# Biased sums moved to ScalarE, pairs of outputs ended one by one, and products in a wait, in a three-block transformer kernel

### Which function is being tuned?

```python
for i in range(DEPTH):                      # DEPTH = 2
    m = ...                                 # attention mixers
    x = _layer_norm(DN_ALPHA * x + m, ln1_g[i], ln1_b[i])
    x = _layer_norm(DN_ALPHA * x + _sq_relu_mlp(x, w_up[i], w_down[i]), ln2_g[i], ln2_b[i])
    gate = jax.nn.sigmoid(x @ ple_w_gate[i] + ple_b_gate[i])
    x = x + gate * (p[i] @ ple_w_proj[i])

def _sq_relu_mlp(x, w_up, w_down):
    return jnp.square(jax.nn.relu(x @ w_up)) @ w_down

# the third block, with u and h of its own
mkv = rms_norm(mem, norm_mem) @ w_mem_kv
h = h + rms_norm(merged @ w_out, norm_mix_post)
u = rms_norm(h, norm_ffn_pre)
gt, up = jnp.split(u @ w_ffn_gate_up, 2, axis=-1)
h = h + rms_norm((jax.nn.silu(gt) * up) @ w_ffn_down, norm_ffn_post)
```

### What does the change do?

It does four things. The eight biased sums X = ACC + bias of each layer norm move from GpSimd to ScalarE, in the MLP after the first half's hidden tiles, in the gate stage one ahead of each output's tanh. `lin_pair` ends its first output before it makes the last low products of the second. In the MLP's loop the maximum with zero of output k comes ahead of the low part of the weights of tile k+3. Ahead of `lin_quad` TensorE makes thirteen 128x512 products of weights, whose result is overwritten.

```diff
--- before.py
+++ after.py
@@ -781,9 +781,6 @@
             pool.wait_ge(sem["mn"], cnt.value("mn", key))
             for j in range(1, DT):
                 done(pool.tensor_tensor(ACC[:, j], ACC[:, j], MEAN, ALU.add), "cen", (key, j))
-            pool.wait_ge(sem["x_lo"], cnt.value("x_lo", (key, DT - 1)))
-            for j in range(DT):
-                done(pool.tensor_scalar(X[:, j], ACC[:, j], VEC[:, b + j:b + j + 1], None, ALU.add), "x_full", (key, j))
 
         def ln_dve(dve, key, g, b):
             dve.wait_ge(sem["mn"], cnt.value("mn", key))
@@ -1281,20 +1278,30 @@
                     if ms[e] >= 2:
                         evac_of(pe, ms[e] - 2)
                     pe.wait_ge(lo_done[slots[e][0]], slots[e][1] + 1)
-                for k in range(DT + 1):
-                    if k < DT:
-                        wait(pe, names[0], (key, k))
-                        for e in range(2):
-                            s = slots[e][0]
-                            pe.matmul(PB[ms[e] % 2][:], WH[:, s, k], rh[:, k], start=k == 0, stop=False)
-                            pe.matmul(PB[ms[e] % 2][:], WL[:, s, k], rh[:, k], start=False, stop=False)
+                def rounded(e, k):
+                    s = slots[e][0]
+                    pe.matmul(PB[ms[e] % 2][:], WH[:, s, k], rh[:, k], start=k == 0, stop=False)
+                    pe.matmul(PB[ms[e] % 2][:], WL[:, s, k], rh[:, k], start=False, stop=False)
+
+                def low(e, k):
+                    return pe.matmul(PB[ms[e] % 2][:], WH[:, slots[e][0], k], rl[:, k], start=False, stop=k == DT - 1)
+                for k in range(DT - 1):
+                    wait(pe, names[0], (key, k))
+                    for e in range(2):
+                        rounded(e, k)
                     if k:
                         wait(pe, names[1], (key, k - 1))
                         for e in range(2):
-                            s = slots[e][0]
-                            x = pe.matmul(PB[ms[e] % 2][:], WH[:, s, k - 1], rl[:, k - 1], start=False, stop=k == DT)
-                            if k == DT:
-                                x.then_inc(used[s], 1)
+                            low(e, k - 1)
+                wait(pe, names[0], (key, DT - 1))
+                wait(pe, names[1], (key, DT - 2))
+                rounded(0, DT - 1)
+                low(0, DT - 2)
+                rounded(1, DT - 1)
+                wait(pe, names[1], (key, DT - 1))
+                low(0, DT - 1).then_inc(used[slots[0][0]], 1)
+                low(1, DT - 2)
+                low(1, DT - 1).then_inc(used[slots[1][0]], 1)
                 st.n += 2
                 st.m += 2
 
@@ -1549,6 +1556,9 @@
                     slots = [st.slot(e) for e in range(4)]
                     for o in (6, 7):
                         pe.wait_ge(sem["brf"], cnt.value("brf", o))
+                    pe.wait_ge(lo_done[slots[0][0]], slots[0][1] + 1)
+                    for _ in range(13):
+                        pe.matmul(PB[2][:], WH[:, slots[0][0], 0], WH[:, slots[0][0], 0:4], start=True, stop=True)
 
                     def rounded(e, k):
                         pe.matmul(PB[2 + e][:], WH[:, slots[e][0], k], rh[:, k], start=k == 0, stop=False)
@@ -1963,6 +1973,10 @@
                 st.n += tiles
                 st.m += outs
 
+            def x_full(key, j):
+                b = VCOL[key[:3] + "_b", int(key[-1])]
+                done(act.activation(X[:, j], ACC[:, j], ACT.Identity, bias=VEC[:, b + j:b + j + 1]), "x_full", (key, j))
+
             def mlp(l):
                 pa = st.n - 1
                 for half in range(2):
@@ -1983,6 +1997,8 @@
                     st.n += 16
                     st.m += 16
                     if half == 0:
+                        for j in range(DT):
+                            x_full(f"ln1_{l}", j)
                         split_loop(16, 8)
 
             def ple(l):
@@ -1998,6 +2014,7 @@
                 for what in PLE_TILES:
                     hi_ahead(act, st)
                     if isinstance(what, int):
+                        x_full(f"ln2_{l}", what)
                         lin_ready(act, st)
                         b, ub = st.bank(0)
                         if what >= 2:
@@ -2542,10 +2559,10 @@
                     hb = (2 * l + half) * 16
                     with dve.Fori(0, 4) as i:
                         for k in range(4):
-                            lo_ahead(dve, st, k, i, 4)
                             lin_ready(dve, st, k, i, 4)
                             b, ub = st.bank(k, i, 4)
                             dve.tensor_scalar(HR[:, k % 2], PB[b][:], 0.0, None, ALU.max).then_inc(evac[b], 1)
+                            lo_ahead(dve, st, k, i, 4)
                             dve.wait_ge(sem["h_hi"], i * 4 + (hb + k + 1))
                             dve.tensor_tensor(HL[:, bass.ds(i * 4 + k, 1), :], HS[:, k % 2:k % 2 + 1], HH[:, bass.ds(i * 4 + k, 1), :].bitcast(F32), ALU.subtract).then_inc(sem["h_lo"], 1)
                     st.n += 16
```

### What did one profiled run look like?

The page is one execution under the profiler, slowest core; times in us unless marked ns, Lnnn a source line. Parts: engine busy times, 40 slices in busy tenths (PEclk is TensorE's granted clock), DMA queues, the critical chain, the costliest instruction groups (busy, mean ns, idle before and its releaser), DMA issues.

```text
span 2249.2 us, 27968 instructions
## 1 busy us (share of the span) xinstructions
PE 2181.4 (97%) x10176; PEld 1724.8 (77%) x10176; DVE 1264.2 (56%) x1992; ACT 884.4 (39%) x1462; POOL 302.1 (13%) x192
## 2 busy tenths in 40 slices
PE   7999999999999999999999999999999999999998
PEld 5767788888777777788888777678778777888886
DVE  5676643343474454643343467397589678544554
ACT  4555442233344444442243354433543444222333
POOL 0000700001330001600001350142000330000001
PEclk9999999999999999999999999999999999999999
DMA  6122233333224231333333334123222232323322
GB/s 173 27 51 92 78 100 100 94 97 100 75 81 114 79 94 57 91 100 99 94 97 99 94 87 108 57 77 106 81 57 74 65 106 72 100 81 112 94 68 73
DMA packets 368307, 196.92 MB, mean 88 GB/s; under 512 B 21040, under 2 KB 362813, under 8 KB 368206
## 3 DMA queue, kind: packets, MB, share of 16 engines
q1 hardware_dynamic: 367794, 195.51, 30.2%
q10 hardware_dynamic: 412, 0.07, 0.0%
HBM read 193.40 MB, written 2.14 MB: 87 GB/s over the span
## 4 chain that ended last, share of the span: by engine, by line
PE 83%; DVE 9%; issue 3%; ACT 3%; POOL 1%; ACTq 0%; DVEq 0%; POOLq 0%
PE PB L400 21%; PE PB L402 21%; PE PB L401 21%; PE PB L483 2%; PE PB L1389 2%; PE PB L529 2%; PE PB L1391 2%; PE PB L1390 2%; PE PB L502 2%; DVE ATT L2923 1%; DVE WL L370 1%; POOL X L786 1%; DVE XL L810 1%; PE PB L1289 0%; PE PB L1375 0%
## 5 line engine op out<-in xcount | busy, mean ns | idle before, releaser
L364 ACT ACTIVATE WH<-RAW 128x1024 fp32r<-128x1024 f32 (+3 forms) x365 | 369.0, 1015 | 374.7 <-PE PB L402 353.4
L400 PE MATMUL PB<-XH,WH 128*128 128x512 f32 x1232 | 488.0, 396 | 7.6 <-DVE HR L2548 2.8
L402 PE MATMUL PB<-XH,WL 128*128 128x512 f32 x1232 | 481.0, 390 | 0.0
L401 PE MATMUL PB<-XL,WH 128*128 128x512 f32 x1232 | 480.7, 390 | 0.0
L380 DVE TENSOR_TENSOR WL<-RAW,WH 128x1024 fp32r<-128x1024 f32 x184 | 237.5, 1291 | 172.5 <-ACT WH L364 162.1
L400 PEld LDWEIGHTS PB<-XH,WH 128*128 128x128 f32 x1232 | 231.4, 188 | 61.6 <-DVE HR L2548 3.6
L402 PEld LDWEIGHTS PB<-XH,WL 128*128 128x128 f32 x1232 | 231.3, 188 | 49.5
L401 PEld LDWEIGHTS PB<-XL,WH 128*128 128x128 f32 x1232 | 231.6, 188 | 47.4 <-issue 0.7
L370 DVE TENSOR_TENSOR WL<-RAW,WH 128x1024 fp32r<-128x1024 f32 (+2 forms) x156 | 189.2, 1220 | 61.0 <-ACT WH L364 60.4
L402 PE MATMUL PB<-HH,WL 128*128 128x512 f32 x512 | 199.3, 389 | 0.0
L401 PE MATMUL PB<-HL,WH 128*128 128x512 f32 x512 | 199.3, 389 | 0.0
(11 more groups left out here) (518 smaller groups left out, 3644.4 us busy)
## 6 DMA issues: line engine op xcount, KB each, us to landing
RAW<-in_w_up SPq DMA_DIRECT2D x64, 512.0 KB, 4.0
RAW<-in_w_down SPq DMA_DIRECT2D x64, 512.0 KB, 3.5
RAW<-in_w_ffn_gate_up SPq DMA_DIRECT2D x44, 512.0 KB, 3.7
RAW<-in_w_gate SPq DMA_DIRECT2D x32, 512.0 KB, 4.1
RAW<-in_od_w_in SPq DMA_DIRECT2D x24, 512.0 KB, 6.2
RAW<-in_w_in SPq DMA_DIRECT2D x24, 512.0 KB, 3.9
RAW<-in_ple_w_gate SPq DMA_DIRECT2D x16, 512.0 KB, 3.6
RAW<-in_w_ffn_down SPq DMA_DIRECT2D x16, 512.0 KB, 4.0
```

Of the source, the lines that this page charges most:

```text
L364: act.activation(WH[:, s, 0:nb], RAW[:, s, 0:nb], ACT.Copy).then_inc(hi_done[s], 1)
L400: pe.matmul(PB[b][0:m, 0:n], WH[:, s, k, 0:m], rh[:, kk, :], start=kk == 0, stop=False)
L401: pe.matmul(PB[b][0:m, 0:n], WH[:, s, k, 0:m], rl[:, kk, :], start=False, stop=False)
L402: x = pe.matmul(PB[b][0:m, 0:n], WL[:, s, k, 0:m], rh[:, kk, :], start=False, stop=kk == last)
```

### What were the times without the change?

| what | value |
|---|---|
| time, median of 3 | 2251.43 us (2251.08 to 2251.73) |
| profiled execution, its time | 2250.94 us |
| its span | 2249.2 us |
| TensorE matmul busy | 2181.4 us, 97% |
| VectorE busy | 1264.2 us, 56% |
| ScalarE busy | 884.4 us, 39% |
| GpSimd busy | 302.1 us, 13% |
| chain of waits, TensorE's share | 83% |
| mean granted TensorE clock | 0.995 |

### What was predicted before the run?

The prediction took the kernel to be bound by TensorE, busy 97% of the span. It summed 2251.4 - 5.4 - 2.0 - 1.4 + 0.6 = 2243.2 us and predicted 2243.3 us, range 2240.5 to 2247.3.

### What happened to the run time?

About level: a run takes 0.14% less time than it did.

The changed kernel takes 2248.14 us in the median (2245.91 to 2248.86, 22 runs) against 2251.40 us (2249.91 to 2251.85, 22 runs): the ratio is 0.9986, with a 95% interval of 0.9980 to 0.9991. It is 3.3 us faster, not 8.1. Timed again later beside the experiments it took 2247.32 us against 2251.39 us, a ratio of 0.9982 (0.9973 to 0.9991). The profiled execution took 2247.03 us (2250.94 before), with a span of 2245.2 us, 4.0 us under that of before. GpSimd's busy time fell from 302.1 to 238.0 us and ScalarE's rose from 884.4 to 903.2 us; TensorE's stayed at 97% of the span.

The account below looks back on a forecast made before the run.

Parts of the forecast that it names:

- The step on the second layer's gate stage: Second layer's last stage: with the biased sums on ScalarE, TensorE's 3.6 us wait for ML and slow stretch go, -5.4 us.
- The step on the MLPs: MLPs of two layers: TensorE's two waits for the maximum, 1.4 us each, fall to about 0.4 us, -2.0 us.
- The step on the ffn pair: Ahead of the ffn pair: thirteen products fill 2.9 us of TensorE's 3.5 us wait for XH, keeping the clock high, -1.4 us.
- two later tanhs: Each gate stage: a biased sum of 0.6 us on ScalarE ahead of the tanh, half of it showing, twice, +0.6 us.
- ScalarE's eight sums in each MLP: Each MLP: about 5 us of sums on ScalarE, claimed covered because weights are split three tiles ahead.

### Why was the prediction wrong?

The forecast was 2243.3 us, 8.1 us gained; 3.3 us came (4.1 when both kernels were timed again). The direction was right, and of the three gains one came in full, one in part and one not at all, while a slow stretch of the clock that the forecast had no term for took some away.

The main cause of the gain is the move of the eight biased sums off GpSimd. Done alone in the kernel before, it took the time to 2248.83 us against 2251.99 us (ratio 0.9986, 0.9977 to 0.9996), the same ratio as the whole change. The interval is wide, 0.9 to 5.2 us; the trace has 3.20 us gained in the second layer's gate stage, alone as in the whole change. TensorE's last wait for ML, VectorE's low part of the memory tokens, shrank from 3.56 to 1.10 us, and the half clock behind it went.

- The step on the second layer's gate stage was that with the sums off GpSimd both TensorE's wait for ML and the slow stretch behind it go, 5.4 us. It was mis-sized: less the forecast's 0.3 us for a later tanh the stage should have given 5.1 us, and it gave 3.20. The slow stretch did go. The wait did not: GpSimd's additions, freed to start early, now run beside VectorE's X, the gated addition of an output, which takes 1.68 us in place of 0.69, and ML stands behind it. TensorE waits 0.90 and 1.10 us, where before it waited 0.31 and 3.56. With the additions held back until X is written, X took 0.69 us, the waits 0.31 and 0.34 us, and the stage gave 4.62 us. So 1.4 us was lost to a collision that the change moves to where TensorE waits for it. With it gone two waits of 0.3 us were still left. The Trainium skill, page "SBUF — State Buffer", section "Who interferes with whom", says that a VectorE instruction with two SBUF inputs contends with a GpSimd instruction that reads SBUF, and one with at most one such input does not. The traces agree: X reads GP and X, both in SBUF, and is lengthened; ML reads one input from PSUM, and two of them took 0.86 us both beside GpSimd's addition at 1315.74 us and without one at 1308.04.
- The step on the MLPs was that with VectorE's maximum put ahead of the low part of weights, and the first output of a pair ended sooner, TensorE's wait for the maximum falls by 2.0 us in two layers. It was right in the trace: the two waits went from 1.40 and 1.39 us to 0.33 each, 2.1 us. With the sums alone moved they stayed at 1.4 us each. How much each of the two reorderings gave, no run separates.
- The step on the ffn pair, the first outputs of the ffn (four at once), was that thirteen products in TensorE's wait keep the clock high and gain 1.4 us. It failed. The clock stayed high, but the end of that stage is set by VectorE: TG, its first gated product, started 0.72 us after RU, the scale that the norm delivers, before and 0.73 us after it now, whether TensorE had been slow or not. TensorE's gain became a wait for TG, 1.29 us in place of 0.62. The changed kernel without the thirteen products took 2248.24 us (ratio 0.9984, 0.9974 to 0.9993), which agrees but would not exclude 1.4 us by itself; the trace decides. They do guard against a longer slow stretch, 7 us, that one profile without them showed and that made VectorE wait 1.37 us; how often it comes was not measured.
- Against the gain stood two later tanhs, one in each gate stage, at 0.3 us each: in the trace 0.2 each. That ScalarE's eight sums in each MLP are covered by the splits of weights three tiles ahead was right; no wait for weights came up in the MLPs.
- What the forecast had no term for: the clock at a wait that the change does not touch. TensorE waits 2.3 us in the recurrent branch for VectorE's masked products in every version. Both profiles of the changed kernel and the one without the thirteen products have the half clock behind it; the kernel before, the one with the sums alone and the one with GpSimd held back have full clock there. It cost 1.4 us in the profiled pair. With eight products put into that wait of the changed kernel the time was 2245.60 us against 2251.99 (ratio 0.9973, 0.9963 to 0.9984); the same products in the kernel before won nothing that can be told (ratio 0.9997, 0.9988 to 1.0006).

Added up for the profiled pair: 3.2 from the gate stage, 2.1 from the MLPs, 0.2 lost in the first layer's gate stage, 0 from the ffn pair and 1.4 lost to the clock in the recurrent branch is 3.7, of 4.0 measured in the spans; the rest is small shifts. Of the 8.1 us, then, in that pair 1.4 went to the collision, 1.4 to a clock gain off the path and 1.4 to a slow stretch elsewhere. The first and last mended together, GpSimd held back and the eight products put in, gave 2244.11 us against 2251.39 us, 7.3 us, and 3.2 us under the changed kernel on the same chip.

That a slow stretch can come in one execution and not in another is shown at two earlier waits: behind 2.8 us at 130 us it came in seven of nine profiles, behind 1.9 us at 252 us in three of nine, and both times kernels with the same code up to there stand on both sides. The Trainium skill, page "TensorE: Matmul & The Clock Gate", section "What's actually happening", says that the window of activity by which the clock gate decides is free-running and does not reset when the kernel starts. That fits a wait of one length with two outcomes. Left open is whether the change makes the slow stretch in the recurrent branch more likely: it came in three of four profiles with the MLPs' reordering and in neither of two without, too few to decide, and the timings' intervals overlap for this one edit.

### What carries over to other kernels?

Before booking a removed wait as gained, ask what the freed engine does next and beside whom: here GpSimd's own next instructions took 1.4 us of it back through VectorE. A higher clock pays only where TensorE is the last to arrive; look at what the first consumer waited for before counting the saved time. And count slow stretches as an expectation over executions, not as a fixed set read from one profile.

### What did the runs show of the hardware?

- VectorE's 128x512 f32 instruction with two SBUF inputs took 0.69 us alone and 1.49 to 1.69 us when GpSimd's 128x512 addition, itself 1.3 us long alone, overlapped it. Beside GpSimd's biased sums, in the kernel before, it took 0.98 us.
- A wait of 2.26 to 2.30 us on TensorE was followed by 4 us at a granted clock of 0.57 or 0.58 in three profiles and by full clock in three others. Behind a wait of 1.9 us in the first layer the clock fell (4 us at 0.60 to 0.65) in three of nine profiles.
- Behind a 3.5 us wait TensorE was slow for 3 us (clock 0.50) in one execution and for 7 us (0.52) in another, with the same wait ahead of it.
